# Attention entry and heads in a new order, row scaling on ScalarE

### What is the reference?

```python
def rms_norm(x, g):
    return x * lax.rsqrt(jnp.mean(x * x, axis=-1, keepdims=True) + EPS) * g

def attention_mixer(h, w_qkv, q_gain, k_gain, w_o):   # h = rms_norm(x)
    qkv = jnp.einsum('btd,de->bte', h, w_qkv)         # 8 query heads, 2 key and 2 value heads of 128
    q, k = rms_norm(q, q_gain), rms_norm(k, k_gain)   # per head
    q, k = apply_axial_rope(q, tables), apply_axial_rope(k, tables)
    s = jnp.einsum('bqkgd,bskd->bkgqs', q_blk, k) * scale
    p = jax.nn.softmax(s, axis=-1)
    o = jnp.einsum('bkgqs,bskd->bqkgd', p, v)
    return jnp.einsum('bte,ed->btd', o, w_o)

x = x + attention_mixer(rms_norm(x), ...)
x = x + (silu(gate) * up) @ w_down                    # after another rms_norm
```

### What was edited?

- The reciprocal roots of a norm are columns (one value per token). Before, a diagonal was made of them on DVE and multiplied by ones; now each column is broadcast and transposed by TensorE. Keys go the same way: their squares are summed into columns (before: spread by the matrix of ones at once), the root is taken on 128x4 values, and the spread is a step of its own (`key_wide`).
- The entry: the first weight unit is split among block 0's norms; block 1's norms run between the projections p = 3 to 10, their low halves on DVE (before on POOL); roots of keys, rope and splits of keys come earlier.
- The heads: the scaling by the inverse row sums is an ACT operation; row maxima stand ahead of the weight splits; the projection beside is cut in other places, and scores come after k = 1, 3, 5, 6 of 8 (before: 1, 3, 5, 7); query roots of block 1 are taken four heads at a time; in head 8 the values are applied between the scores of head 9; block 0's outputs are cast on ACT and subtracted on POOL (before: six of eight both on POOL).

```diff
             def wide(k, b, out):
-                pe.wait_ge(n_diag, 2 * (k - 1) + b + 1)
-                pe.matmul(out[:, :], ones[:, :], diag[k][:, :], start=True, stop=True).then_inc(n_wide, 1)
+                pe.wait_ge(n_rstd, 2 * (k - 1) + b + 1)
+                spread(n_inv, NT * b, out).then_inc(n_wide, 1)
+            def spread(cols, first, out):
+                for i in range(NT):
+                    ins = pe.transpose(out[:, i * P:(i + 1) * P],
+                                       cols[:, first + i:first + i + 1].to_broadcast([P, P]), ident[:, :])
+                return ins
...
+            def key_wide(p, out):
+                pe.wait_ge(p_r, p + 1)
+                if p == N_PROJ + 1:
+                    pe.wait_ge(p_fin, KVH + 1)
+                spread(k_inv, key_cols(p).start, out).then_inc(p_wide, 1)
...
-            for quarter in range(3):
-                project(0, b_gate[0], 0, quarter)
-            mean_square(2, 1, b_up[1])
+            project(0, b_gate[0], 0)
+            project(1, b_gate[1], 0, range(4))
             for r in range(12, 16):
                 sum_square(2, r, b_up[1])
-            project(0, b_gate[0], 0, 3)
-            project(1, b_gate[1], 0, 0)
-            project(1, b_gate[1], 0, 1)
+            project(1, b_gate[1], 0, range(4, KC))
+            key_wide(0, b_up[0])
             wide(2, 1, b_up[1])
...
             for a in range(16):
                 turn_probs(a, range(3))
-                for i in range(4):
-                    beside(a, i)
-                    if a + 1 < 16:
-                        score(a + 1, i)
-                    if i == 0:
-                        turn_probs(a, [3])
+                beside(a, (0, 1) if a > 0 else (2,))
+                if a + 1 < 16:
+                    score(a + 1, 0)
+                turn_probs(a, [3])
+                beside(a, (2, 3) if a > 0 else (3,))
+                if a + 1 < 16:
+                    score(a + 1, 1)
+                beside(a, (4, 5))
+                if a + 1 < 16:
+                    score(a + 1, 2)
+                beside(a, (6,))
+                if a + 1 < 16:
+                    score(a + 1, 3)
+                beside(a, (7,))
                 attend(a)
...
+            def normalise(s):
+                act.wait_ge(a_rinv, s + 1)
+                col = slice(s % 8, s % 8 + 1)
+                nc.scalar.activation(prob[:, s % 4, :], prob[:, s % 4, :], ACT.Copy, scale=rinv[:, col]
+                                     ).then_inc(a_prob, 1)
...
                 if a + 1 < 16:
-                    exps(a + 1)
+                    exps(a + 1, (0,))
+                    splits_after(a - 1)
+                    for i in range(1, 4):
+                        if kind == "s":
+                            o0_halves((2 * i - 2, 2 * i - 1))
+                        exps(a + 1, (i,))
+                        normalise(4 * (a + 1) + i - 1)
+                    normalise(4 * (a + 1) + 3)
...
                 if kind == "p":
                     gain(n, b_side[0])
-                    if n > N_PLAIN:
-                        head_root(n - 1, b_side[1])
+                    if a == 4:
+                        late_root(0)
...
             for p in range(3, N_PLAIN):
+                if p - 2 < KC:
+                    norm_full(1, p - 2)
                 head_inverse(p - 1)
-                if p < N_PLAIN - 1:
-                    rope(p - 1)
+                rope(p - 1)
+                if p - 2 < KC:
+                    norm_lo(1, p - 2)
                 split_next(unit_of("p", p))
...
-                nc.vector.tensor_scalar(prob[:, s % 4, :], prob[:, s % 4, :], rinv[:, col], None,
-                                        ALU.mult).then_inc(a_prob, 1)
...
+                turned_lo(a, range(3))
                 if a + 1 < 16:
-                    softmax(a + 1, 0)
+                    row_max(s)
+                turned_lo(a, (3,))
                 if a + 1 < 16:
-                    softmax(a + 1, 1)
+                    row_max(s + 1)
+                    row_inverse(s)
+                    splits_after(a - 1)
+                    row_max(s + 2)
+                    row_inverse(s + 1)
+                    row_max(s + 3)
+                    row_inverse(s + 2)
+                    row_inverse(s + 3)
```

More of the change, by code:

```diff
@@ L555, in q_cols, with key_cols @@
             return slice(T // P * a, T // P * (a + 1))
+        def key_cols(p):
+            j = KVH * (p // N_PROJ) + p % N_PROJ
+            return slice(NT * j, NT * (j + 1))
         @block.tensor
@@ L820, in _, with project @@
             swiglu(0)
-            def project(p, out, bank_free, quarter=None):
+            def project(p, out, bank_free, ks=range(KC)):
                 b, u = p // N_PROJ, unit_of("p", p)
-                if quarter in (None, 0):
+                if 0 in ks:
                     if bank_free > 0:
@@ L831, in project @@
                     pe.wait_ge(w_lo, u + 1)
-                for k in range(KC) if quarter is None else range(2 * quarter, 2 * quarter + 2):
+                for k in ks:
                     whi, wlo = w_chunk(u, k)
@@ L848, in head_square @@
                     pe.wait_ge(p_sqrt, bank_free)
[L849 to L855, removed]
+                if p == KVH:
+                    pe.wait_ge(p_fin, 1)
+                elif p == KVH + 1:
+                    pe.wait_ge(n_stat, 4)
+                for i in range(NT):
+                    ins = pe.matmul(out[:, i:i + 1], qsq[p % 2][:, i * P:(i + 1) * P], ones[:, 0:1],
+                                    start=True, stop=True)
+                ins.then_inc(p_ms, 1)
+            def key_wide(p, out):
[3 more added lines that the diff above has]
+                spread(k_inv, key_cols(p).start, out).then_inc(p_wide, 1)
             def values(b, banks, quarter):
@@ L922, in turn_probs, with attend @@
                     ins.then_inc(pt_filled, 1)
-            def attend(a):
+            def attend(a, tiles=range(4)):
                 b, kv = a // 8, a % 8 // 4
-                if a >= 1:
+                if 0 in tiles and a >= 1:
                     pe.wait_ge(o_copied, a)
-                for sc in range(4):
+                elif 0 in tiles:
+                    pe.wait_ge(p_fin, 2 * KVH)
+                for sc in tiles:
                     pe.wait_ge(a_ptlo, 4 * a + sc + 1)
@@ L940, in project_out @@
                         pe.wait_ge(wo_added, w - 1)
-                    else:
-                        pe.wait_ge(p_sqrt, NB * N_PROJ)
-                for k in range(HEADS) if quarter is None else range(2 * quarter, 2 * quarter + 2):
+                    elif w == 1:
+                        pe.wait_ge(p_sqrt, NB * N_PROJ)
+                    else:
+                        pe.wait_ge(p_gain, NB * N_PROJ)
+                for k in ks:
                     if w == KC:
@@ L974, in _ @@
+            late_values(1)
+            score(0, 1)
+            key_wide(N_PLAIN - 1, b_up[0])
+            late_values(2)
+            score(0, 2)
+            late_values(3)
+            score(0, 3)
+            beside(0, (0, 1))
             pe.wait_ge(p_sqrt, N_PLAIN)
-            pe.wait_ge(v_lo_done, 2)
             for a in range(16):
                 turn_probs(a, range(3))
-                for i in range(4):
-                    beside(a, i)
-                    if a + 1 < 16:
-                        score(a + 1, i)
-                    if i == 0:
-                        turn_probs(a, [3])
+                if BESIDE[a][0] == "s":
+                    head_square(BESIDE[a][1], b_side[1][:, NT * (KC - 1):], 0)
+                    score(a + 1, 0)
+                    turn_probs(a, [3])
+                    score(a + 1, 1)
+                    attend(a, (0, 1))
+                    score(a + 1, 2)
+                    attend(a, (2,))
+                    score(a + 1, 3)
+                    attend(a, (3,))
+                    continue
+                beside(a, (0, 1) if a > 0 else (2,))
+                if a + 1 < 16:
+                    score(a + 1, 0)
+                turn_probs(a, [3])
+                beside(a, (2, 3) if a > 0 else (3,))
+                if a + 1 < 16:
+                    score(a + 1, 1)
+                beside(a, (4, 5))
+                if a + 1 < 16:
+                    score(a + 1, 2)
+                beside(a, (6,))
+                if a + 1 < 16:
+                    score(a + 1, 3)
+                beside(a, (7,))
@@ L1037, in keep_wide @@
                 act.wait_ge(n_wide, 2 * (k - 1) + b + 1)
-                nc.scalar.copy(stat[b][:, :], src[:, :]).then_inc(n_stat, 1)
+                dst = stat_of[b] if k == 2 else stat[b]
+                nc.scalar.copy(dst[:, :], src[:, :]).then_inc(n_stat, 1)
             def norm_hi(b, c):
@@ L1043, in norm_hi @@
                 act.wait_ge(n_full, i + 1)
-                nc.scalar.copy(half_hi[b][:, c, :], full[i % 2][:, :]).then_inc(n_hi, 1)
```

(133 more changed lines are left out.)

187 lines of the change are left out of this document (86 added, 101 removed).

### Where does the old version spend its time?

How to read it: one execution, slowest core, us unless ns; L and a number is a source line. 1 busy time by engine, 2 the same in 40 slices (tenths; PEclk the granted TensorE clock), 3 DMA queues, 4 the chain that set the end, 5 groups by cost and what they waited for, 6 DMA issues and landing times.

```text
span 1806.7 us, 21412 instructions
## 1 busy us (share of the span) xinstructions
PE 1730.5 (96%) x7941; PEld 1429.2 (79%) x7941; DVE 1183.8 (66%) x1644; ACT 762.1 (42%) x1157; POOL 149.2 (8%) x120
## 2 busy tenths in 40 slices
PE   7989999999999999889898899989999999999998
PEld 6867888888888888778676788768888888878887
DVE  5687566566657665565877877886566566476744
ACT  5543333333333344433577555343333333343432
POOL 1000000000000003132222412300000000000000
PEclk9999999999999999889999999999999999999999
DMA  4004333233285332144112112123324333393333
GB/s 171 24 18 144 102 94 116 88 110 118 82 296 187 99 95 75 59 110 124 47 53 58 31 47 72 46 87 114 96 94 127 95 100 111 113 355 99 95 99 120
DMA packets 185787, 188.43 MB, mean 104 GB/s; under 512 B 8354, under 2 KB 138452, under 8 KB 185684
## 3 DMA queue, kind: packets, MB, share of 16 engines
q1 hardware_dynamic: 112884, 150.36, 25.7%
q10 hardware_dynamic: 72800, 36.70, 7.1%
HBM read 137.23 MB, written 44.56 MB: 101 GB/s over the span
## 4 chain that ended last, share of the span: by engine, by line
PE 41%; DVE 4%; issue 2%; ACT 2%; DMA 1%; SPq 0%; DVEq 0%; ACTq 0%
PE bank L725 21%; PE bank L750 12%; PE bank L564 7%; DVE raw_max L2105 1%; ACT pt_hi L1482 1%; PE bank L920 1%; DVE pt_lo L2159 0%; ACT aw L1005 0%; DMA raw<-act_d 0%; DVE nmax L2111 0%; PE bank L772 0%; DVE aw L1566 0%; DVE f_t L1618 0%; DVE ring L1692 0%; ACT L1392 0%
## 5 line engine op out<-in xcount | busy, mean ns | idle before, releaser
L725 PE MATMUL bank<-h_T,ring 128*128 128x512 f32 x2112 | 503.9, 391 | 15.3 <-DVE ring L1692 8.8
L725 PEld LDWEIGHTS bank<-h_T,ring 128*128 128x128 f32 x2112 | 397.1, 188 | 103.0 <-issue 10.8
L750 PE MATMUL bank<-a,w 128*128 128x512 f32 x1848 | 421.1, 390 | 1.7 <-DVE a L1766 1.7
L750 PEld LDWEIGHTS bank<-a,w 128*128 128x128 f32 x1848 | 346.5, 188 | 74.6 <-issue 3.0
L725 PE MATMUL bank<-h_B,ring 128*128 128x512 f32 x1584 | 384.4, 392 | 6.1 <-DVE ring L1692 5.7
L725 PEld LDWEIGHTS bank<-h_B,ring 128*128 128x128 f32 x1584 | 298.5, 189 | 70.6 <-DVE ring L1692 6.5
L1692 DVE TENSOR_TENSOR ring<-raw,ring 128x512 fp32r<-128x512 f32 (+1 forms) x180 | 146.8, 817 | 47.6 <-ACT ring L1110 47.2
L1110 ACT CAST ring<-raw 128x512 fp32r<-128x512 f32 (+1 forms) x180 | 128.5, 717 | 76.0 <-PE bank L725 54.7
L1762 DVE TENSOR_TENSOR w<-wd_A,w 128x1024 fp32r<-128x1024 f32 x72 | 82.8, 1150 | 100.0 <-ACT w L1181 100.0
L1181 ACT CAST w<-wd_A 128x1024 fp32r<-128x1024 f32 x72 | 70.6, 980 | 176.1 <-PE bank L750 176.1
L564 PE MATMUL bank<-half_hi,aw 128*128 128x512 f32 x320 | 117.2, 426 | 11.9 <-DVE aw L1566 10.5
(11 more groups left out here) (173 smaller groups left out, 2093.1 us busy)
## 6 DMA issues: line engine op xcount, KB each, us to landing
act_d<-tmp SPq DMA_DIRECT2D x154, 256.0 KB, 3.2
raw<-in_ffn_w_gate_up ACTq DMA_DIRECT2D x70, 512.0 KB, 3.9
raw<-act_d SPq DMA_DIRECT2D x70, 512.0 KB, 3.6
wd_A<-in_ffn_w_down SPq DMA_DIRECT2D x40, 512.0 KB, 8.5
raw<-in_attn_w_qkv SPq DMA_DIRECT2D x24, 512.0 KB, 4.0
raw<-in_ffn_w_gate_up SPq DMA_DIRECT2D x18, 512.0 KB, 4.2
raw<-in_attn_w_o SPq DMA_DIRECT2D x16, 512.0 KB, 3.9
tmp<-tmp SPq DMA_DIRECT2D x80, 64.0 KB, 2.0
```

The lines of the kernel that those rows point to most:

```text
L725: ins = pe.matmul(out[:, :], w, m, start=k in (1, 2, 5) and j == 0 and t == 0, stop=k in (2, 3, 4) and j == 3 and t == 2, skip_group_check ...
L750: ins = pe.matmul(banks[m][:, :], w, h, start=q in (0, 1, 3) and first and t == 0, stop=q in (1, 5, 6) and jj == NBLK - 1 and t == 2, skip ...
```

### How long did it take before?

| | us |
|---|---|
| median of three runs (lowest, highest) | 1813.45 (1808.76, 1819.37) |
| the profiled execution's own time, its span | 1808.54, 1806.7 |
| busy over the span: PE, DVE, ACT, POOL | 1730.5, 1183.8, 762.1, 149.2 |

### What was expected?

The prediction took the stretch as bound by TensorE but not filled by it; gains of about 6 (entry), 11 (heads) and 2 us (clock), less 3 us of added work, gave 16 us, 1813.5 to 1797 us, range 1783 to 1812.

### Faster or slower?

Faster: a run takes 1.5% less time than it did.

The kernel takes 1785.37 us (median of 4 runs, 1783.33 to 1787.15) against 1811.11 us (4 runs of the kernel before): the ratio is 0.9852, 95% interval 0.9814 to 0.989, so 25.7 us are gone. The profiled executions have spans of 1806.7 and 1781.5 us.

A forecast was written before the change was run, and what follows sets the result against it.

The forecast's parts named there:

- The entry, forecast at 6 us of idle time: Attention entry: about 6 of 10.5 us of TensorE waiting for a projection weight's low half behind block norms come back.
- The slice that the forecast called the worst: 20 us before the change: TensorE busy 15.2 us at granted clock 0.91, VectorE busier at 16.4 us.
- The clock, forecast at 2 us: Attention entry to head 11: some 2 us come back through a higher granted TensorE clock.
- Added TensorE work, forecast at 3 us: Spreading the key roots: about 3 us of added TensorE work, counted against the gains.
- The heads, forecast at 11 us: Heads: about 11 of 20.4 us of TensorE waits for exponentials, scaled probabilities and a turned tile's low half come back.
- the step that put relief of VectorE first: Heads: moving the scaling to ScalarE takes 0.56 us a row tile, 2.2 us a head, off VectorE.
- The other side: Heads: two scalings in ScalarE's queue delay transposes 1.2 us a head, costing 19 us, ending near 1827 us; slower: chance 0.10.

### Why was the prediction right, and where it was not?

**Direction and time.** A gain of 16 us to 1797 us was forecast; it was 25.7 us, to 1785.4 us, inside the range and nearer to its lower end. The main cause of the outcome is the entry: from block 0's column sums to the first score it takes 123.1 us where it took 143.7, since TensorE no longer stands there for weights still being split (waits of 6.63 and 3.88 us) and is granted more clock. These 20.6 us are most of the gain. From the first score to the end of head 9 another 8.3 us are gained.

**The entry, forecast at 6 us of idle time.** This term was mis-sized. Idle time there fell from 11.4 us (6.63, 3.88 and 0.90) to 1.95, so 9.5 us came back, and no wait for a weight is left. The slice that the forecast called the worst, 980 to 1000 us with TensorE busy for 15.2 of 20 us, was not: in the 20 us up to the first projection, from 715.8 us, it was busy for 13.4. The reason given, that the first split no longer stands behind all norms, was only a part of it. With that split put back behind the norms, nothing else, the entry grew by 0.6 us; with the spread of block 0's inverse roots one down-projection block later, so that its norms start later, by 3.6 us; with both by 10.1 us, and the kernel took 1795.9 us, with a wait of 5.76 us at the first projection. Either move alone covers for much of what the other does. The second part is block 1's norms: with all eight in one row again ahead of the weight splits, the entry grew by 8.1 us and the kernel took 1792.6 us. Together the two are 18.2 of the 20.6 us, if they add.

**The clock, forecast at 2 us.** This was the most undersized term: some 8.5 us came back in the entry, estimated as length times what the clock lacks of full speed. The first two projections had a mean granted clock of 0.68 behind the 6.63 us wait, and have 0.82; the stretch behind the second wait had 0.94, and has 1.00. The two kernels that brought a wait of 5.5 to 5.8 us back also brought stretches at 0.50 back behind it. With the 5.76 us wait put back, the entry was 10.1 us longer, so a wait of this length was paid nearly twice here. But only some 5.5 us of the clock lost before lay directly behind the two long waits. Another 5 us were lost from 745 to 755 us, where TensorE is busy in the records, and 3.5 us are still lost in such a place after the change: why that loss shrank stays open.

**Added TensorE work, forecast at 3 us.** It did not come at that size. Spreading a root by four transposes takes 0.60 us, where the multiplication of ones by a diagonal took 1.02 us, and that nearly pays for the extra step of the keys: a key now takes column sums (0.95 us) and a spread in place of one multiplication of 1.02 us, so four keys and four norms come to about 0.4 us more in all, an estimate from these rows. Between the starts of the two spreads behind the heads it is 40.39 us, and was 40.83.

**The heads, forecast at 11 us.** The size came out (9.3 us in heads 1 to 6, 5.7 in heads 7 to 9, less 3.8 lost by head 0, counted from block 1's values: 11.2 us, of which 2.9 us lie ahead of the first score and so also in the entry's 20.6), but the step that put relief of VectorE first was wrong. With the scaling back on VectorE and all else as after, the kernel took 1782.4 us, no slower, TensorE had no idle time in heads 1 to 6, and from the first score to the end of head 9 the time was the same within 0.2 us. That holds in the new order; what the relief of VectorE would be worth in the old one was not tried. What the heads gained from is which work stands ahead of the first exponential of the next head. With the weight splits ahead of the row maxima again, heads 1 to 6 took 4.3 us more; with a square root, and so two table loads of 1.28 us, in six of the heads as well, 8.4 us more, of 9.3 gained, and TensorE's idle time in these heads was 8.3 us (8.1 before the change, 0.8 after it). In the new order the same roots cost 1.8 us, since ScalarE's added time then lies behind TensorE's work. In heads 7 to 9 the two together took back 5.2 of the 5.7 us, but several things were moved there at once, and putting the scaling back on VectorE also cost 2.6 us there, so that the shares are not told apart.

**The other side.** Two scalings at the end of ScalarE's queue were feared to hold up each head by 1.2 us. They do hold up the transposes, but in heads 1 to 6 by 0.8 us in all; it is in head 0 (5.5 us) and at head 9 (4.4 us), where TensorE's list has little other work ahead of the transposes, that the wait is long. A scaling is 0.71 us on ScalarE, not the 0.6 estimated.

### What carries over to other kernels?

A wait of a pipelined TensorE is worth more than its length where the granted clock falls behind it: price both from the rows, here 9.5 us of idle time less in the entry, and an estimated 5.5 us of clock that had been lost directly behind the two long waits. When a wait names an operation, look along the whole list ahead of it on that engine and back to what started that list; two moves can each look small when undone alone (3.6 and 0.6 us here, 10.1 us together), because either one covers for the other. And before work is moved to another engine, ask whether its place in the queue, not its engine, holds up the next stage: with the order mended, the move itself brought nothing here (1782.4 us with it undone, 1785.4 with it).

### What was not expected of the hardware?

The granted clock also fell where the records show TensorE busy all the time. In the entry after the change it was 0.82 for 19.41 us with no wait in or ahead of it; in the kernel with only the first split moved back the same stretch was granted 1.00 and took 16.35 us, and a dip (0.95 over 72.56 us, nearly all of it from 815 to 825 us, at 0.66) came later in the entry instead, there behind a wait of 1.95 us. Before the change and after it the clock fell in that first stretch while TensorE ran matmuls of one column (40 in 6.58 us, 32 in 4.91 us); it ran 32 such matmuls in the kernel with 1.00 as well, so the cause stays open. Such a dip, worth 1.8 to 3.6 us by length times what the clock lacks of full speed, moved through the entry from trace to trace, so that single stretches there should be compared with that in mind; the sum from column sums to first score is steadier (123.1 to 123.7 us in five kernels whose entry is as after or nearly so; 121.5 in the sixth).
